# Weighing the values in full fp32, one matmul for a head in its half of the array's columns, in a streaming encoder layer

**Profiler page.** How to read it: one execution, slowest core, us unless ns; L and a number is a source line. 1 busy time by engine, 2 the same in 40 slices (tenths; PEclk the granted TensorE clock), 3 DMA queues, 4 the chain that set the end, 5 groups by cost and what they waited for, 6 DMA issues and landing times.

```text
span 281.0 us, 4683 instructions; the slowest of 8 cores (276.9 to 281.0 us)
## 1 busy us (share of the span) xinstructions
PE 266.2 (95%) x1987; PEld 246.4 (88%) x1987; DVE 115.7 (41%) x209; ACT 73.0 (26%) x143; POOL 52.0 (19%) x54
## 2 busy tenths in 40 slices
PE   7898999989999999999999999999999999999980
PEld 6576769889999986859899999999999999998970
DVE  0599999655677475411812311110000000206156
ACT  4373015344445364423210310011000000003150
POOL 3599970100740000011070000000000000000003
PEclk9999999979999999999999999999999999999997
DMA  6998318995755537999999999999999970000002
GB/s 141 279 317 273 110 56 226 299 382 177 197 127 177 161 102 206 288 344 326 327 341 356 306 327 328 327 342 345 354 322 305 281 275 0 2 0 2 0 2 77
DMA packets 21797, 61.88 MB, mean 220 GB/s; under 512 B 4048, under 2 KB 6480, under 8 KB 21520
## 3 DMA queue, kind: packets, MB, share of 16 engines
q1 hardware_dynamic: 21488, 61.34, 68.2%
q10 hardware_dynamic: 288, 0.23, 0.2%
HBM read 60.30 MB, written 1.26 MB: 219 GB/s over the span
## 4 chain that ended last, share of the span: by engine, by line
PE 75%; POOL 9%; DMA 6%; issue 4%; DVE 3%; SPq 2%; ACT 1%; DVEq 0%; POOLq 0%; ACTq 0%
PE ps L596 31%; PE ps L722 20%; POOL ss L1143 5%; PE ps L486 4%; DMA w_raw<-w_stream 4%; PE ps L410 4%; PE ps L411 3%; PE ps L412 3%; PE ps L512 2%; POOL x_sqr L1146 2%; PE ps L522 2%; PE ps L566 2%; DMA x_raw<-x_t 1%; PE ps L547 1%; DVE rs L1085 1%
## 5 line engine op out<-in xcount | busy, mean ns | idle before, releaser
L596 PE MATMUL ps<-xg,w_raw 128*128 128x132 f32 x512 | 58.0, 276 | 0.4 <-DVE xg L916 0.4
L596 PEld LDWEIGHTS ps<-xg,w_raw 128*128 128x128 f32 x512 | 57.7, 190 | 0.6 <-DVE xg L916 0.6
L722 PE MATMUL ps<-hid,w_raw 128*128 128x132 f32 x512 | 57.8, 276 | 0.0
L722 PEld LDWEIGHTS ps<-hid,w_raw 128*128 128x128 f32 x512 | 57.7, 190 | 0.0
L1146 POOL TENSOR_TENSOR yg<-yg,rs 128x528 f32<-128x528 f32 (+1 forms) x3 | 3.8, 1270 | 142.3 <-DVE rs L1085 128.6
L1119 DVE SCALAR_TENSOR_TENSOR hr<-ps,rf 128x264 f32<-128x264 f32 x16 | 6.7, 431 | 35.5 <-PE ps L596 35.3
L410 PE MATMUL ps<-xs,w_part 128*128 128x336 f32 x64 | 21.1, 329 | 0.0
L412 PE MATMUL ps<-xs,w_part 128*128 128x336 f32 x64 | 20.3, 317 | 0.0
L411 PE MATMUL ps<-xs,w_part 128*128 128x336 f32 x64 | 20.2, 316 | 0.0
L486 PE MATMUL ps<-xg_own,w_raw 128*128 128x132 f32 (+1 forms) x128 | 18.2, 308 | 2.0 <-DMA w_raw<-w_stream 2.0
L486 PEld LDWEIGHTS ps<-xg_own,w_raw 128*128 128x128 f32 x128 | 17.9, 206 | 2.2 <-DMA w_raw<-w_stream 2.2
(11 more groups left out here) (131 smaller groups left out, 374.0 us busy)
## 6 DMA issues: line engine op xcount, KB each, us to landing
w_raw<-w_stream SPq DMA_DIRECT2D x97, 512.0 KB, 9.9
bias<-bias_p SPq DMA_DIRECT2D x8, 320.0 KB, 3.3
x_raw<-x_t SPq DMA_DIRECT2D x7, 346.0 KB, 10.8
kc<-cache_k SPq DMA_DIRECT2D x1, 1024.0 KB, 7.4
vc<-cache_v SPq DMA_DIRECT2D x1, 1024.0 KB, 12.1
xa<-x_t SPq DMA_DIRECT2D x1, 528.0 KB, 14.5
w_raw<-w_stream SPq DMA_DIRECT2D x2, 256.0 KB, 5.5
inv<-inv_n SPq DMA_DIRECT2D x1, 296.0 KB, 12.5
```

Of the source, the lines that this page charges most:

```text
L596: mm = pe.matmul(out, w[:, k, :], right(k), start=(first and k == ks[0]), stop=(last and k == ks[-1]), skip_group_check=shared)
L722: mm = pe.matmul(out_at(1, m), w[:, k, :], hid[:, f, :], start=(f == 0), stop=(f == FT - 1))
```

**Timings so far.**

- time, three runs: 283.46, 284.07, 305.08 us (median 284.07)
- profiled execution, first to last instruction of the slowest core: 281.0 us
- the eight cores: 276.9 to 281.0 us
- TensorE matmul busy: 266.2 us, 95%
- VectorE / ScalarE / GpSimd busy: 115.7 / 73.0 / 52.0 us
- HBM read: 60.30 MB, 219 GB/s over the span
- chain that ended last: TensorE 75%, GpSimd 9%, DMA 6%

**Computes.**

```python
def band_attention(q, kb, vb, qpos, kpos, kvalid, rel_bias):
    s = jnp.einsum("bnqhd,bnkhd->bnhqk", q, kb).astype(jnp.float32) * ATTN_SCALE
    ...
    s = jnp.where(kvalid[None, :, None, None, :], s + bias[None], NEG_INF)
    pr = jax.nn.softmax(s, axis=-1).astype(vb.dtype)
    return jnp.einsum("bnhqk,bnkhd->bnqhd", pr, vb)
```

**Change tried.** The values are kept once, as fp32 (`v_all`), and so are the turned probabilities (`pt`). `weigh` makes, for each tile of 128 keys and each of the two heads, one full fp32 matmul: 64 dimensions of values as weights, the head's 128 queries as columns, with its result in the head's own 64 partitions of the bank. VectorE's subtractions for the low parts are gone (`gained_low` for the values, `turned_low`), and so is GpSimd's addition that put the values together for the store. One copy takes a pair's result from the bank instead of two. The semaphores follow.

```diff
--- before.py
+++ after.py
...
@@ -166,16 +166,13 @@
         return t
 
     kk = [late(f"kk{h}", [ALL_KEYS], F32R) for h in range(N_HEADS)]
-    v_h = late("v_h", [KEY_TILES, D_ATTN], F32R)
-    v_l = late("v_l", [KEY_TILES, D_ATTN], F32R)
+    v_all = late("v_all", [KEY_TILES, D_ATTN])
     vs = late("vs", [D_ATTN])
     vs_low = late("vs_low", [D_ATTN])
     bias = [late(f"bias{s}", [KEYS]) for s in range(2)]
-    v_new_t = at("v_new_t", [D_ATTN], ("late", o))
     prob = [late(f"prob{s}", [KEYS]) for s in range(2)]
     xg_own = at("xg_own", [KT, U_COLS], ("late", o))
-    pt_h = late("pt_h", [KEY_TILES, 2, P], F32R)
-    pt_l = late("pt_l", [KEY_TILES, 2, P], F32R)
+    pt = late("pt", [KEY_TILES, 2, P])
     kt = at("kt", [ALL_KEYS], ("keys", 0))
     ks = at("ks", [PAIRS, DEC], ("keys", 4 * ALL_KEYS))
     x_sqr = [at(f"x_sqr{s}", [XC], ("q", s * XCB)) for s in range(2)]
@@ -257,12 +254,12 @@
         wv_high, wv_low, wk_high, wk_low, w_used = sem("wv_high"), sem("wv_low"), sem("wk_high"), sem("wk_low"), sem("w_used")
         x_high, x_low, xs_put, x_sq, ss_sum, own_gained = sem("x_high"), sem("x_low"), sem("xs_put"), sem("x_sq"), sem("ss_sum"), sem("own_gained")
         in_mm, in_root, in_diag, in_inv = sem("in_mm"), sem("in_root"), sem("in_diag"), sem("in_inv")
-        v_mm, v_high, v_low, v_whole, vs_turned, vs_sum, vs_put = sem("v_mm"), sem("v_high"), sem("v_low"), sem("v_whole"), sem("vs_turned"), sem("vs_sum"), sem("vs_put")
+        v_mm, v_put, vs_turned, vs_sum, vs_put = sem("v_mm"), sem("v_put"), sem("vs_turned"), sem("vs_sum"), sem("vs_put")
         k_mm, k_t, k_high, k_low, ks_put = sem("k_mm"), sem("k_t"), sem("k_high"), sem("k_low"), sem("ks_put")
         q_put, q_high, q_low, qs_put = sem("q_put"), sem("q_high"), sem("q_low"), sem("qs_put")
         u_put, u_run, u_diff = sem("u_put"), sem("u_run"), sem("u_diff")
         s_mm, s_max, s_exp, s_inv, s_norm = sem("s_mm"), sem("s_max"), sem("s_exp"), sem("s_inv"), sem("s_norm")
-        t_mm, t_high, t_low, pv_mm, heads_put = sem("t_mm"), sem("t_high"), sem("t_low"), sem("pv_mm"), sem("heads_put")
+        t_mm, t_put, pv_mm, heads_put = sem("t_mm"), sem("t_put"), sem("pv_mm"), sem("heads_put")
         ss_mm, ss_max, ss_exp, ss_inv, ss_norm = sem("ss_mm"), sem("ss_max"), sem("ss_exp"), sem("ss_inv"), sem("ss_norm")
         ts_mm, ts_put, pvs_mm, weighed_put = sem("ts_mm"), sem("ts_put"), sem("pvs_mm"), sem("weighed_put")
         back_mm, sample_put = sem("back_mm"), sem("sample_put")
@@ -374,8 +371,8 @@
             sp.dma_start(p_own[:, :, :], p_t).then_inc(p_in, 16)
             for r in range(W_Q + 3, W_K1):
                 load(r)
-            sp.wait_ge(v_whole, 1)
-            sp.dma_start(v_new, v_new_t[:, :]).then_inc(v_out, 16)
+            sp.wait_ge(v_put, 1)
+            sp.dma_start(v_new, v_all[:, 0, :]).then_inc(v_out, 16)
             sp.wait_ge(vs_put, 1)
             sp.dma_start(vs_new, vs[0:DEC, :]).then_inc(v_out, 16)
             store_k(0)
@@ -490,11 +487,11 @@
                 keys(0, quarter)
 
             pe.wait_ge(own_gained, 1)
-            pe.wait_ge(v_low, 2)
+            pe.wait_ge(v_put, 2)
             for j in range(PAIRS):
                 own_tile(W_Q + j, ps[:, j // 2, OWN * (j % 2):OWN * (j % 2 + 1)], slice(C_OWN, C_OWN + OWN))
 
-            pe.wait_ge(v_low, 4)
+            pe.wait_ge(v_put, 4)
             for g in range(GROUPS):
                 own_tile(W_U + g, ps[:, 2 + g // 2, U_COLS * (g % 2):U_COLS * (g % 2 + 1)], slice(0, U_COLS))
 
@@ -517,22 +514,22 @@
                 if h == 0:
                     pe.wait_ge(u_put, 1)
                 else:
-                    pe.wait_ge(t_low, h)
+                    pe.wait_ge(t_put, h)
                 for i in range(KEY_TILES):
                     mm = pe.transpose(flat[:, 1024 + P * i:1024 + P * (i + 1)], prob[h % 2][:, P * i:P * (i + 1)], ident[:, :])
                 mm.then_inc(t_mm, 1)
 
             def weigh(j):
 
-                pe.wait_ge(t_low, 2 * j + 2)
+                pe.wait_ge(t_put, 2 * j + 2)
                 if j == 0:
-                    pe.wait_ge(v_low, KEY_TILES)
+                    pe.wait_ge(v_put, KEY_TILES)
                 else:
-                    pe.wait_ge(heads_put, 2 * j)
-                dims = slice(P * j, P * (j + 1))
+                    pe.wait_ge(heads_put, j)
                 for i in range(KEY_TILES):
-                    th, tl = (t[:, i, :, :].rearrange("p e q -> p (e q)") for t in (pt_h, pt_l))
-                    mm = mm3(ps[:, 4, 0:2 * P], v_h[:, i, dims], v_l[:, i, dims], th, tl, i == 0, i == KEY_TILES - 1)
+                    for e in range(2):
+                        dims = slice(P * j + HEAD * e, P * j + HEAD * (e + 1))
+                        mm = pe.matmul(ps[rows(e), 4, 0:P], v_all[:, i, dims], pt[:, i, e, :], start=(i == 0), stop=(i == KEY_TILES - 1))
                 mm.then_inc(pv_mm, 1)
 
             def sample_scores():
...
@@ -780,7 +777,7 @@
             act.wait_ge(in_inv, 2)
             for t in range(KEY_TILES):
                 act.wait_ge(v_mm, t + 1)
-                times(v_h[:, t, :], ps[:, t, :], rt[:, t:t + 1]).then_inc(v_high, 1)
+                times(v_all[:, t, :], ps[:, t, :], rt[:, t:t + 1]).then_inc(v_put, 1)
             act.wait_ge(w_used, W_V + 4)
             copy(vs_low[0:DEC, :], ps[DEC:2 * DEC, KEY_TILES, :]).then_inc(vs_turned, 1)
 
@@ -807,14 +804,13 @@
                 act.activation(prob[h % 2][:, :], prob[h % 2][:, :], ACT.Exp, scale=-1.0, bias=neg_max[:, h:h + 1],
                                accum_out=row_sum[:, h:h + 1]).then_inc(s_exp, 1)
 
-            def turned_high(h):
+            def turned_put(h):
                 act.wait_ge(t_mm, h + 1)
-                copy(pt_h[:, :, h % 2, :], flat[:, 1024:1024 + KEYS].rearrange("p (i q) -> p i q", q=P)).then_inc(t_high, 1)
+                copy(pt[:, :, h % 2, :], flat[:, 1024:1024 + KEYS].rearrange("p (i q) -> p i q", q=P)).then_inc(t_put, 1)
 
             def put_heads(j):
                 act.wait_ge(pv_mm, j + 1)
-                for e in range(2):
-                    copy(mix[rows(e), j, OWN_S:OWN], ps[rows(e), 4, P * e:P * (e + 1)]).then_inc(heads_put, 1)
+                copy(mix[:, j, OWN_S:OWN], ps[:, 4, 0:P]).then_inc(heads_put, 1)
 
             def put_pool(half):
                 act.wait_ge(map_mm, half + 1)
@@ -831,8 +827,8 @@
                     put_pool(0)
                 keys_high(j + 1, 0)
                 exps(b)
-                turned_high(a)
-                turned_high(b)
+                turned_put(a)
+                turned_put(b)
                 keys_high(j + 1, 1)
             put_pool(1)
             act.wait_ge(ss_max, 1)
@@ -841,11 +837,11 @@
             put_heads(PAIRS - 2)
             exps(N_HEADS - 2)
             exps(N_HEADS - 1)
-            turned_high(N_HEADS - 2)
+            turned_put(N_HEADS - 2)
             act.wait_ge(ts_mm, 1)
             copy(pts[:, 0:S_TILES - 1, :], ps[:, 1, 0:(S_TILES - 1) * DEC].rearrange("p (i r) -> p i r", r=DEC)).then_inc(ts_put, 1)
             copy(pts[0:DEC, S_TILES - 1, :], ps[0:DEC, 1, (S_TILES - 1) * DEC:S_TILES * DEC]).then_inc(ts_put, 1)
-            turned_high(N_HEADS - 1)
+            turned_put(N_HEADS - 1)
             act.wait_ge(pvs_mm, 1)
             copy(weighed_s[0:DEC, :], ps[0:DEC, 0, :]).then_inc(weighed_put, 1)
             put_heads(PAIRS - 1)
@@ -948,10 +944,6 @@
             dve.reciprocal(rt[0:DEC, KEY_TILES:KEY_TILES + 1], rt[0:DEC, KEY_TILES:KEY_TILES + 1]).then_inc(in_inv, 1)
             dve.reciprocal(rb[:, :], rb[:, :]).then_inc(in_inv, 1)
             dve.wait_ge(in_inv, 3)
-            for t in range(KEY_TILES):
-                dve.wait_ge(v_high, t + 1)
-                gained_low(v_l[:, t, :], ps[:, t, :], rt[:, t:t + 1], v_h[:, t, :]).then_inc(v_low, 1)
-
             def sample_values():
 
                 dve.wait_ge(vs_turned, 1)
@@ -1021,10 +1013,6 @@
                 dve.wait_ge(s_inv, h + 1)
                 dve.tensor_scalar(prob[h % 2][:, :], prob[h % 2][:, :], inv_sum[:, h:h + 1], 1.0, ALU.mult, ALU.mult).then_inc(s_norm, 1)
 
-            def turned_low(h):
-                dve.wait_ge(t_high, h + 1)
-                sub(pt_l[:, :, h % 2, :], flat[:, 1024:1024 + KEYS].rearrange("p (i q) -> p i q", q=P), pt_h[:, :, h % 2, :]).then_inc(t_low, 1)
-
             for j in range(PAIRS - 1):
                 a, b = 2 * j, 2 * j + 1
                 maxima(a)
@@ -1033,9 +1021,7 @@
                 maxima(b)
                 keys_low(j + 1, 0)
                 normalize(b)
-                turned_low(a)
                 keys_put(j + 1, 1)
-                turned_low(b)
                 keys_low(j + 1, 1)
                 if j == 0:
                     split_keys(3)
@@ -1052,8 +1038,6 @@
             normalize(N_HEADS - 2)
             maxima(N_HEADS - 1)
             normalize(N_HEADS - 1)
-            turned_low(N_HEADS - 2)
-            turned_low(N_HEADS - 1)
 
```

(7 more changed lines are left out.)

**Effect.** New time over old: 0.9891, so faster.

The changed kernel takes 280.31, 281.15 and 281.30 us where the kernel before takes 283.13 to 284.49 us (five runs): a ratio of 0.9891, 95% interval 0.9842 to 0.9941, about 3 us less. (Three further runs of the changed kernel, at 305 us, had two cores of one die at a granted clock of 0.89 and are left out, as is the 305.08 us of before.)

A forecast was written before the change was run, and what follows sets the result against it. TensorE was taken to bound the kernel; a weighing of about 1.7 us a pair, 1.8 with the split change, against 1.83 before, and nothing from VectorE, left the time where it was: 283.7 us, range 281.7 to 286.0.

The forecast's parts named there:

- TensorE bounds the attention: Wherever the change acts, from 70.70 to 126.00 us, TensorE is busy without a gap at a granted clock of 1.00.
- The price of a full fp32 matmul: In the weighing on TensorE: two records a matmul, about 218 ns for 128 columns; ten in a row take 2.18 us.
- only half of the overlap would come about: In the weighing, a weight load for the other half can be late: about 1.7 us a pair, 1.8 with the split change.
- The case of full overlap: In the weighing, both array halves work wholly at the same time: about 1.3 us a pair, 2 us less in all.
- An allowance of 0.15 us at each change of the array's split: Around the weighing on TensorE: some 0.15 us added at each change of the array's split.
- nothing is gained from the work taken off VectorE: In the attention, subtractions of 0.82 us for a head and the values' low parts are off the path: no gain.

**Why the prediction was wrong: the halves overlapped in full.**

The main cause of the measured outcome is that neighbouring matmuls of the two heads, each in its own 64 columns of the array, run at the same time. A weighing of a pair of heads fell from between 1.84 and 1.98 us to 1.24 us. With only the order of the same matmuls changed, so that neighbours share a half, it went back up to 1.95 us (on another chip, at the same granted clock of 1.00), and the attention stage from 51.18 to 54.02 us, longer than the 53.85 us (median of cores) of the kernel before.

- That TensorE bounds the attention, so that its own records price the weighing: right. It is busy for 33.27 of 33.30 and 19.86 of 19.90 us after the change, at a granted clock of 1.00, and the feed-forward product behind it is 57.60 us before and after. That a busy TensorE waits for nothing did not follow (last point).
- The price of a full fp32 matmul, 218 ns for 128 columns in two records: right. The records come at 109 ns, and with one fp32 matmul over the whole array for both heads (256 columns) they come at 216 ns, ten of them 2.16 us, so full fp32 by itself loses against the rounded parts.
- That only half of the overlap would come about, 1.7 to 1.8 us a weighing: wrong, and the main step that failed. It was argued from weight loads 0.43 us apart, for weights 32 columns wide and all in one place of the array:

```profile
118.92 3.62 PE L566 MATMUL ps<-vc,pts 128*32 128x512 f32 x8
```

Each of these matmuls has 512 columns, and 0.43 us is what 512 columns take at the pace of 0.109 us for 128. The loads in question began with the matmul before them and were done 0.32 us ahead of their own, so none was late, and nothing in those rows bore on two parts of the array. In the changed kernel the loads, too, come in pairs, and two matmul records begin every 0.109 us. The case of full overlap, which the prediction priced at 1.3 us a weighing and 2 us in all but did not hold for the likeliest, is the one that happened: a weighing takes 1.24 us, and without VectorE's part (last point) the stage is 2.0 us shorter.
- An allowance of 0.15 us at each change of the array's split: taken from no row, but about right, at 0.12 us a weighing. In front of the two weighings that follow key matmuls, 0.25 us lie between the two starts where it was 0.15 us before; in front of the other two, which follow narrower matmuls, nothing changed (0.13 and 0.52 us). Behind three of the weighings the next few matmuls take 0.10 us longer than before. The Trainium skill, "TensorEngine Tiling (Array Packing)", section "Key Properties", says that different tiles can load weights and multiply in parallel, and that changing the tiling mode drains the engine. The trace agrees with the first in the paired records, and the 0.09 us in front and 0.10 us behind are what this case shows beside the second.
- That nothing is gained from the work taken off VectorE: wrong too, by 0.3 to 0.8 us. In the kernel before, the second turning of the first three pairs waited for VectorE's subtraction, on every core: 0.31 us on core 0, from which the prediction read a TensorE without a gap, and 0.62 us in the median of cores. A matmul's record there lasts 0.32 us and the next starts after 0.155 us, so the records still touch when a start comes 0.1 us late, and the busy share stays full. With the subtractions put back into the changed kernel, the attention stage grew by 0.27 to 0.59 us on four cores.

The sum, by the attention stage: of the 2.67 us between the medians, some 0.6 us are the waits for the subtractions, and some 2.0 us come from the weighing. These 2.0 us are 2.6 us in the four weighings themselves (core 0 of before, 7.56 us, to 4.97 us), less 0.5 us in front of and behind them and 0.1 us not followed further. Full overlap alone, by the prediction's own price, would have been 282.1 us; the 281.15 us measured is below it and below the range, mainly since VectorE's part had been put at nothing. The ratio gives 3.1 us (1.7 to 4.5 us by its interval); the few tenths above 2.67 us are within that interval and were not traced further.

**What to carry to other kernels.**

Where a product has at most 64 result rows a head, give each head its own half of the array's columns and let the two halves alternate in the program order: here that took ten full fp32 matmuls from 1.95 us to 1.24 us, and made them cheaper than fifteen rounded ones over the whole array (1.84 to 1.98 us), half of whose product was thrown away. Rounded parts in the halves were not measured. Price such a change for both cases, overlap and none, and take neither from rows of matmuls that all lie in one place. Before work of another engine is called hidden, compare the starts of the matmuls that need it with the end of that work, on several cores: here the busy share was full and the list of waits of the slowest core empty, and still 0.3 us went by there, and up to 0.8 us on others.

**What the runs showed of the hardware that was not expected.**

The overlap reaches beyond neighbours. With all of the first head's matmuls ahead of the second's in the program, 20 records at 109 ns should have taken 2.2 us, but took 1.95 us: after the seventh record, at 0.705 us, the next began 6 ns later, and for some 0.4 us two records began every 0.11 us. The eighth record is also the only one besides the first that lasts 323 ns. The records do not name the half, but by pace and length matmuls of the other half began while three records of the first half still stood in line. The same order of starts is found on all six cores with a clock of 1.00.
